# A mixture-of-experts layer on one core: the combine step is split and moved, and one weight chunk comes in two transfers

### What does this kernel compute?

```python
gu = xb @ w_gate_up[e] + b_gate_up[e]                  # 1024 x 2048
gate = jnp.minimum(gu[:, :D_FF], SWIGLU_LIMIT)
up = jnp.clip(gu[:, D_FF:], -SWIGLU_LIMIT, SWIGLU_LIMIT)
act = (up + 1) * gate * jax.nn.sigmoid(gate * SWIGLU_ALPHA)
return act @ w_down[e] + b_down[e]                     # 1024 x 1024
```

### What was edited?

What is edited:

* **Tile 2 of the residual** is laid out anew: its 64 tokens fill all 128 partitions, the first 512 of the width above, the other 512 below. So its combine is two matmuls over the full array (in place of four of half height), and `accumulate` has five additions a pass in place of six. The final norm of tile 2 follows this layout.
* **`combine`** does only tile 0 after chunk 0. Tiles 1 and 2 are done in the new `combine_rest`, behind the up half of chunk 3.
* **`gather(b + 1)`** moves from behind the up half to ahead of chunk 3.
* **`turn` and `places`** now stand ahead of the transposes of the activation, not behind them.
* **On ScalarE** `place` is copied in four instructions: tile 0 early, tiles 1 and 2 after `comb_mm` says that tile 2 is combined. The sigmoid and the clamp of the gate are cut in two halves of 256 columns.
* **On VectorE** `gathered` moves ahead of the additions for tiles 1 and 2.
* **Behind the last pass**, `combine_last` does the high part of all tiles before the remainder.
* **Chunk 0** is loaded as two transfers of 1 MB. The first waits for the new semaphore `gs_half`, which TensorE signals after the first of the two k steps of chunk 0; the second waits for `gs_used`, and `latter_full` tells its arrival.

```diff
+                if c == 0:
+                    slot = ring[:, EXPERT_SLOT[c], :].rearrange("p (k n) -> p k n", k=k)
+                    sp.dma_start(slot[:, 0:1, :], rows[:, h, k0:k0 + 1, :]).then_inc(w_full[EXPERT_SLOT[c]], 16)
+                    if first is not None:
+                        sp.wait_ge(s["gs_used"], first)
+                    sp.dma_start(slot[:, 1:2, :], rows[:, h, k0 + 1:k0 + 2, :]).then_inc(latter_full, 16)
...
-            used = ["gs_used", "gs_used1", "gs_used2", "gu_mm", "ds_used", "d_mm"]
+            used = ["gs_half", "gs_used1", "gs_used2", "gu_mm", "ds_used", "d_mm"]
...
             def expert_pass(b):
 
-                act.wait_ge(s["g_ready"], b + 1)
-                a.activation(sg, ug, ACT.Sigmoid, scale=ALPHA).then_inc(s["sig_ready"], 1)
                 act.wait_ge(s["ct_mm"], b + 1)
-                act.wait_ge(s["comb_mm"], 6 * b + 6)
-                a.activation(place[:, :], PS[:, 5, 0:128 * NT], ACT.Copy).then_inc(s["c_ready"], 1)
+                act.wait_ge(s["comb_mm"], 5 * b + 2)
+                a.activation(place[:, 0:128], PS[:, 5, 0:128], ACT.Copy)
                 act.wait_ge(s["xe_mm"], b + 2)
                 a.activation(xe, bank(3), ACT.Copy).then_inc(s["xe_ev"], 1)
+                for q in range(2):
+                    part = slice(256 * q, 256 * q + 256)
+                    act.wait_ge(s["g_ready"], 2 * b + q + 1)
+                    a.activation(sg[:, part], ug[:, part], ACT.Sigmoid, scale=ALPHA).then_inc(s["sig_ready"], 1)
+                act.wait_ge(s["comb_mm"], 5 * b + 5)
+                a.activation(place[:, 128:256], PS[:, 5, 128:256], ACT.Copy)
+                for h in range(2):
+                    at0 = 256 + 64 * h
+                    last = a.activation(place[64 * h:64 * h + 64, at0:at0 + 64], PS[64 * h:64 * h + 64, 5, at0:at0 + 64], ACT.Copy)
+                last.then_inc(s["c_ready"], 1)
...
+            def combine_rest(b):
+
+                pe.wait_ge(s["o_ev"], 5 * (b + 1) + 4)
+                for part in range(2):
+                    spread(1, part, OUT_BANKS)
+                pe.wait_ge(s["g_ready"], 2 * (b + 1) + 2)
+                for part in range(2):
+                    spread(2, part, OUT_BANKS)
...
                     if c < GU_CHUNKS - 1:
                         for kk in range(2):
+                            if c == 0 and kk == 1:
+                                last.then_inc(s["gs_half"], 1)
+                                pe.wait_ge(latter_full, 16 * n + 16)
                             for m in range(2):
                                 last = gate_up(kk, m)
...
-                if beside:
-                    gather_first(1)
-                else:
-                    gather(b + 1)
+                combine_rest(b - 1)
+                turn(b + 1)
+                pe.wait_ge(s["c_ready"], b + 2)
+                places(b + 1)
                 pe.wait_ge(s["act_ready"], b + 1)
                 pe.wait_ge(s["at_ev"], b + 1)
                 for c in range(4):
                     last = tr(PS[:, 4, 128 * c:128 * c + 128], every_fourth(ac, c))
                 last.then_inc(s["at_mm"], 1)
-                pe.wait_ge(s["c_ready"], b + 2)
-                places(b + 1)
-                turn(b + 1)
                 pe.wait_ge(s["at_ev"], b + 2)
```

More of the change, by code:

```diff
@@ L348, in _ @@
                     sp.wait_ge(s[used[c]], first)
-                    load_expert(e, c)
+                    load_expert(e, c, first)
             for t in range(2):
@@ L756, in _ @@
             a.activation(stat[:, 11:12], stat[:, 10:11], ACT.Sqrt)
[L757 to L762, removed]
+            for t in range(2):
+                act.wait_ge(s["o_ev"], 5 * total + 2 * t + 4)
+                step(a.activation(r6[:, 0:D], x[:, t, :], ACT.Square, accum_out=stat[:, t:t + 1]))
+                a.activation(stat[:, 3 + t:4 + t], stat[:, t:t + 1], ACT.Sqrt,
+                             scale=1.0 / D, bias=stat[:, 10:11]).then_inc(s["sqrt4"], 1)
+            act.wait_ge(s["o_ev"], 5 * total + 7)
+            step(a.activation(r6[:, 0:HALF], x[:, 2, 0:HALF], ACT.Square, accum_out=stat[:, 2:3]))
+            for h in range(2):
+                other = slice(64 - 64 * h, 128 - 64 * h)
+                last = a.activation(stat[64 * h:64 * h + 64, 12:13], stat[other, 2:3], ACT.Identity,
+                                    scale=1.0 / D, bias=stat[other, 10:11])
+            step(last)
+            a.activation(stat[:, 5:6], stat[:, 2:3], ACT.Sqrt, scale=1.0 / D, bias=stat[:, 12:13]).then_inc(s["sqrt4"], 1)
         @block.vector
@@ L1156, in gathered, with accumulate @@
                                 ALU.mult).then_inc(s["xt_ev"], 1)
[L1158 to L1164, removed]
+            def accumulate(n, tiles, banks):
+                for t in tiles:
+                    for h in range(2 if t < 2 else 1):
+                        dve.wait_ge(s["comb_mm"], n + 2 * t + h + 1)
+                        xx = x[:, t, 512 * h:512 * h + 512]
+                        v.scalar_tensor_tensor(xx, bank(banks[2 * t + h]), gprev[:, t:t + 1], xx, ALU.mult, ALU.add)\
+                            .then_inc(s["o_ev"], 1)
             positions_of(0, 0)
@@ L1239, in expert_pass @@
                 dve.wait_ge(s["gates_held"], b + 2)
-                accumulate(6 * b, 0)
-                accumulate(6 * b, 1)
+                if first:
+                    dve.wait_ge(s["rows_split"], 1)
+                accumulate(5 * b, range(1), OUT_BANKS)
                 dve.wait_ge(s["ct_mm"], b + 1)
@@ L1811, in gates_turned, with combine_last @@
+            def combine_last(b):
+                pe.wait_ge(s["c_ready"], b + 2)
+                pe.wait_ge(s["o_ev"], 5 * (b + 1) + 2)
+                for part in range(2):
+                    pe.wait_ge(s[("yy_ready", "yyl_ready")[part]], b + 2)
+                    for t in range(NT):
+                        spread(t, part, LAST_BANKS)
             def gates_turned():
@@ L1839, in expert_pass @@
                     if c == outputs:
-                        combine(b - 1, 0)
-                        combine(b - 1, 1)
+                        combine(b - 1)
+                    if c == GU_CHUNKS - 1:
+                        if beside:
+                            gather_first(1)
+                        else:
+                            gather(b + 1)
                     pe.wait_ge(w_full[EXPERT_SLOT[c]], expert_arrival(c) + 16 * n)
@@ L1908, in _ @@
                 expert_pass(b, pe.value_load(turn_of[0:1, bass.ds(b, 1)], min_val=0, max_val=NE - 1), outputs=1)
-            for t in range(NT):
-                combine(total - 1, t)
+            combine_last(total - 1)
 def head_of(group, n):
```

110 lines of the change are left out of this document (68 added, 42 removed).

### What did one profiled run look like?

How to read it: one execution, slowest core, us unless ns; L and a number is a source line. 1 busy time by engine, 2 the same in 40 slices (tenths; PEclk the granted TensorE clock), 3 DMA queues, 4 the chain that set the end, 5 groups by cost and what they waited for, 6 DMA issues and landing times.

```text
span 1283.7 us, 17240 instructions
## 1 busy us (share of the span) xinstructions
PE 1243.4 (97%) x6406; PEld 542.4 (42%) x6407; DVE 497.1 (39%) x996; ACT 207.6 (16%) x407; POOL 37.6 (3%) x64
## 2 busy tenths in 40 slices
PE   6999999999999999999999999999999999999996
PEld 5655754664333343333333334333334333333332
DVE  2643645457433333333323334233333233233334
ACT  1131224452100111001101001010011100011102
POOL 2000002400000000000000000000000000000000
PEclk9999999999999999999999999999999999999998
DMA  9623125238999969999987999996999999699995
GB/s 323 219 80 118 66 89 194 72 134 315 419 430 427 428 271 428 429 427 427 427 380 323 427 428 427 427 428 289 417 427 428 428 426 426 276 431 426 426 426 202
DMA packets 48010, 436.33 MB, mean 340 GB/s; under 512 B 6229, under 2 KB 7373, under 8 KB 19318
## 3 DMA queue, kind: packets, MB, share of 16 engines
q1 hardware_dynamic: 43984, 429.41, 80.5%
q0 software_dynamic: 2080, 6.48, 1.5%
q10 hardware_dynamic: 1926, 0.18, 0.1%
HBM read 432.33 MB, written 3.72 MB: 340 GB/s over the span
## 4 chain that ended last, share of the span: by engine, by line
PE 82%; DMA 13%; DVE 2%; issue 1%; ACT 1%; POOL 0%; ACTq 0%; SPq 0%; DVEq 0%; POOLq 0%
PE PS L1848 34%; PE PS L1888 17%; DMA ring<-in_w_gate_up_dram 12%; PE PS L1339 6%; PE PS L1348 5%; PE PS L1806 5%; PE PS L1294 4%; PE PS L1774 4%; PE PS L1350 1%; DMA dsk<-in_d_skip_dram 1%; PE PS L1642 1%; PE PS L1831 1%; PE PS L1616 1%; PE PS L1500 1%; PE PS L1503 0%
## 5 line engine op out<-in xcount | busy, mean ns | idle before, releaser
L1848 PE MATMUL PS<-ring,r 128*64 128x512 f32 x2304 | 520.0, 596 | 11.9 <-DMA ring<-in_w_gate_up_dram 11.3
L1848 PEld LDWEIGHTS PS<-ring,r 128*64 128x64 f32 x2304 | 158.6, 137 | 314.9 <-issue 281.1
L1888 PE MATMUL PS<-ring,r 128*64 128x512 f32 x1152 | 255.1, 595 | 0.3
L1163 DVE SCALAR_TENSOR_TENSOR r<-PS,gprev,r 128x512 f32<-128x512 f32 (+1 forms) x222 | 152.4, 741 | 113.6 <-PE PS L1806 112.1
L1888 PEld LDWEIGHTS PS<-ring,r 128*64 128x64 f32 x1152 | 82.2, 137 | 148.4 <-issue 146.2
L1266 DVE TENSOR_TENSOR yy<-PS,yy 128x512 fp32r<-128x512 f32 x36 | 24.9, 692 | 249.8 <-ACT yy L747 249.8
L736 ACT ACTIVATE r<-r 128x512 f32<-128x512 f32 x36 | 22.7, 629 | 504.9 <-DVE r L1249 504.9
L1249 DVE TENSOR_SCALAR r<-PS 128x512 f32<-128x512 f32 x36 | 24.9, 692 | 202.6 <-PE PS L1848 202.6
L1339 PE MATMUL PS<-r,ring 128*128 128x323 f32 x320 | 91.3, 442 | 2.1 <-ACT r L523 2.1
L1294 PE MATMUL PS<-ident,r 128*128 128x128 f32 (+5 forms) x490 | 80.6, 295 | 10.7 <-DVE r L782 9.9
L1294 PEld LDWEIGHTS PS<-ident,r 128*128 128x128 f32 (+5 forms) x490 | 61.5, 183 | 35.6 <-issue 17.6
(11 more groups left out here) (321 smaller groups left out, 742.4 us busy)
## 6 DMA issues: line engine op xcount, KB each, us to landing
ring<-in_w_gate_up_dram SPq DMA_DIRECT2D x96, 2048.0 KB, 16.3
ring<-in_w_down_dram SPq DMA_DIRECT2D x64, 2048.0 KB, 16.7
ring<-in_w_gate_up_dram SPq DMA_DIRECT2D x64, 1024.0 KB, 16.4
ring<-in_w_in_dram SPq DMA_DIRECT2D x8, 2048.0 KB, 14.8
ring<-in_w_out_dram SPq DMA_DIRECT2D x3, 2048.0 KB, 7.5
r<-in_x_prompt_dram SPq DMA_DIRECT2D x2, 512.0 KB, 3.9
r<-in_x_prompt_dram POOLq DMA_DIRECT2D x2, 512.0 KB, 4.4
out_dram<-r POOLq DMA_DIRECT2D x2, 512.0 KB, 5.5
```

The lines of the kernel that those rows point to most:

```text
L1163: v.scalar_tensor_tensor(xx, PS[0:rows, out_banks(t)[h], :], gprev[0:rows, t:t + 1], xx, ALU.mult, ALU.add)\
L1848: last = mm(PS[64 * h:64 * h + 64, m, :], xt[:, k % 4, k // 4, :], w[:, kk, D * m + 512 * h:D * m + 512 * h + 512], start=False, stop=(k = ...
L1888: last = mm(PS[64 * h:64 * h + 64, 2, :], at[:, kk, c, :], w[:, kk, 512 * h:512 * h + 512], start=(c == 0 and kk == 0), stop=(c == 1 and k ...
```

### How fast was the old version?

| | |
|---|---|
| median of 3 runs | 1284.58 us |
| the profiled execution | 1285.43 us |
| its span (first to last instruction) | 1283.7 us |
| TensorE busy | 1243.4 us, 97% of the span |
| VectorE busy | 497.1 us, 39% |
| ScalarE busy | 207.6 us, 16% |
| moved by DMA | 436.33 MB, mean 340 GB/s |
| mean granted clock of TensorE | 0.996 of full speed |

### Did it help?

Change in run time: +1.5%.

The changed kernel takes 1303.12 us (median of 4 runs, 1301.42 to 1306.38), the kernel before 1284.49 us beside it: a ratio of 1.0146, 95% interval 1.0126 to 1.0165. It is slower by 18.6 us.

A forecast was written before the change was run, and what follows sets the result against it. TensorE's queue was taken as the bound, with 16.0 us of weight waits. Passes +34.0, waits -16.0, pass 0 +1.3, tail -0.9 gave +18.4 us: 1303.0 from the 1284.58 median; range 1291 to 1312.

The forecast's parts named there:

- The bound: TensorE's own queue sets most pass time; 16.0 us are waits for weights, which vanish when eight passes exceed 217.5 us.
- The pass: One expert pass on TensorE grows from 26.51 to 27.48 us, +0.97; over 35 passes +34.0 us.
- Outside the window: Pass before the up half hands over: gather +1.73, tile 1's combine leaving -0.47, tile 2's -0.81; sum +0.45 us.
- Inside it: From the up half's handover to the down projection: start moves from 3.34 to 3.86 us after it, +0.52.
- Second, and larger: End of pass: nothing covers ScalarE's copy of the transposed activation, so TensorE idles some 0.75 us every pass.
- TensorE now idles some 0.75 us: Ahead of the down projection, waiting for ScalarE's copy of the transposed activation, in every pass.
- The copies of `place`: Three ScalarE copies that `places` waits for: 0.50 us taken, between bounds of 0.34 and 0.94.
- Pass 0: First pass, where the float32 gather leaves the window: +1.3 us, between +0.5 and +2.
- The tail: After the last pass: five additions instead of six and a half-width last output, -0.9 us until the last store.
- DMA idle for more than 9.6 us: Sign expected in the trace after the change, at each two-block expert.
- rival 3: Weights stay the bound and the change brings them sooner: 2 us a DMA cycle, 1278 to 1282 us; 5%.
- rival 4: TensorE's clock falls in the new idle time; waits up to 1.8 us in passes 12 and 13 spoke against; under 1%.

The follow-up runs named there:

- the run with 0.59 us of it exposed: Changed kernel with the end of the pass ordered `turn`, transposes of the activation, `places`: 1295.84 us, ratio 1.0088.
- the run with none: Changed kernel with the end of the pass ordered transposes of the activation, `places`, `turn`, as in the kernel before: 1295.73 us, ratio 1.0078.
- the best version: Changed kernel's tile 2 layout, all three tiles combined behind chunk 0, the kernel before's order behind the up half, chunk 0 in one transfer: 1283.01 us, ratio 0.998.
- the last run: The best version with all tiles combined behind chunk 1 instead of chunk 0, and chunk 0 in two transfers: 1286.32 us, ratio 1.0003.

### Why was the prediction right?

* **The bound.** Right: once a pass exceeds an eighth of the DMA cycle it counts whole, and the 16.0 us of waits vanish. The passes 1 to 34 are 27.45 to 27.47 us apart, two-block experts included. But the prediction had them vanish whatever the split does. Without it 3.0 us of the 16.0 stay.
* **The pass.** 27.48 predicted, 27.46 measured. Outside the window +0.45 predicted; measured 589.42 - 572.62 = 16.80 against 16.26 in the earlier trace rows, +0.54 with the 0.1 of the handover that I had put inside the window. Inside it +0.52 predicted, and 3.74 + 0.1 against 3.34 is +0.50.
* **What makes it grow.** The sum is right, since it follows the chain: transposes later by 0.52 us, and from them to the down projection 1.51 us as before. The words around it are not. "Second, and larger", the exposed copy, is no cost of its own: the run with 0.59 us of it exposed is as fast as the run with none. All of the window's growth is that the transposes start late, behind `places` and its wait, which the prediction called the smaller of the two. "TensorE now idles some 0.75 us" came out as 0.76, and 0.23 for `c_ready`, but idle times say where TensorE stands, not what the order costs.
* **The copies of `place`.** I took 0.50 us; they took 0.60 (590.86 to 591.46). The Trainium skill's price (ScalarE: Activation LUTs, What ACT_TABLE_LOAD costs) had given an estimate of 0.59 and was nearer. That this does not show in the sum is luck: the hop from the copies to `places` was 0.06 us (I had 0.11), `places` 0.18 (0.22), and from the transposes to the down projection 1.46 (1.51).
* **Pass 0**: +1.3 predicted, +1.7 measured, inside the bounds given; the wait for VectorE's one-hots was 0.52 us where I had 0.3. **The tail**: -0.9 predicted; the last pass and the tail together are some 0.15 shorter with a pass 0.95 longer, so -1.1. With 35 x 0.95 and -16.0 the measured terms make +17.9.
* **Wrong: DMA idle for more than 9.6 us** at each two-block expert. It is 12.4 at the first and 9.0 to 9.4 at the others. The step that failed is that this line left out the split, which the same prediction says starts the engines 1.75 us sooner: without the split the idle times are 14.3 and 10.3 to 10.4, and there the line holds.
* **Wrong in rival 3**: the split "takes 1.75 us from" the cycle. It takes it from the idle time (7.9 us), and 1.3 of it is lost again within 10 us. With passes as short as before, the run with the split alone did not come near 1278 us.
* **Wrong in rival 4**: TensorE did not wait "up to 1.8 us" at once in passes 12 and 13. The longest wait for weights there is 1.25 us, the row at 657.32 below, so these passes say nothing about longer stretches.

```profile
657.32 4.51 PE L1848 MATMUL PS<-ring,r 128*64 128x512 f32 x20 [1.25 <-DMA ring<-in_w_gate_up_dram]
```

### What carries over to other kernels?

In a queue written by hand, work that seems to lie about freely can be the cover of a chain through other engines. Before such a piece is moved, write down the chain (who is ready when, and what fills TensorE until then). What counts is when each link of the chain starts. A piece with a wait of its own, put ahead of a link whose input is ready, delays all that follows; a gap behind the link costs nothing as long as the chain is the longer of the two.

When DMA engines stand still because a ring is full, an earlier release of one slot is no gain by itself; look at the issue times of the next four or five transfers, and at the GB/s while the engines are busy. Releasing the next slot sooner as well was not enough here either (1291.6 us). And where two resources are nearly tied, a gain on one comes back as a wait on the other: of 35 x 0.15 = 5.3 us less work in the best version, some 1.8 us remained.

### What did the runs show that was not expected?

The granted clock of TensorE fell in every second pass when each pass held one idle stretch of 1.60 us, and that cost 1.7 us each time (passes of 29.9 and 28.2 us). It also fell behind two of the five waits of 1.9 us in the run with the combine behind chunk 1, and behind all three of 2.34 us in the last run. In all the other kernels here, whose longest idle stretch in a pass was 1.3 us, it fell in no pass. What decides between two stretches of the same length no run shows.

So the gather moved alone, for which +1.7 us a pass and some +45 us in all had been expected, measured +74 us: idle time of TensorE can cost a second time through the clock.
